# Eight-core transformer kernel: square roots straight from PSUM on ScalarE, halved last gathers, residual summed in PSUM, earlier own-weight loads, and zero products in TensorE's waits

### What is the reference?

```python
def second_block(x, ...):
    h = concatenate([meta, x])                      # 16 meta tokens ahead of 256
    z = rmsnorm(h, g_mix) @ w_in
    conv_val, conv_gate, rwkv_in, gate_logits = split(z)
    y_a = conformer_conv(conv_val, conv_gate, ...)  # conv, layer norm, silu, @ w_conv_out
    y_b = rwkv7_mix(rwkv_in, ...)                   # scan over time, group norm, bonus, gate, @ w_rwkv_out
    gate_a, gate_b = split(sigmoid(gate_logits))
    h = h + (gate_a * y_a + gate_b * y_b) @ w_o
    h = h + peer_ffn(rmsnorm(h, g_ffn), w_q, sub_keys, expert_u, expert_v)
    return rmsnorm(h, g_final)[:, 16:]

def rmsnorm(x, g):  return x * rsqrt(mean(x * x) + 1e-6) * g

def peer_ffn(x, w_q, sub_keys, expert_u, expert_v): # for each token:
    q = (x @ w_q).reshape(tokens, 8, 2, 128)
    s = einsum('thcd,hcnd->thcn', q, sub_keys)      # 2 x 128 scores for each of 8 heads
    e, best_s = the 16 best of the sums of the 16 best of each half
    gate = softmax(best_s)
    act = gelu(einsum('td,ted->te', x, expert_u[e]), approximate=False)
    return einsum('te,ted->td', gate * act, expert_v[e])
```

### What was edited?

- Mean, epsilon and root of the norms are one ScalarE activation that reads the sum in PSUM; VectorE's separate scaling goes. The residual is added in PSUM by TensorE (a product with the identity, accumulated with the turned output rows).
- Seven calls of `stay_warm` put 3, 4, 11, 3, 3, 3 and 4 products with a matrix of zeros in front of TensorE's waits, from the end of the recurrence to the query projection. Their results are never read.
- The second and third "out" pairs no longer wait for the end of the carries (`carry_sum`); each is issued when the pair ahead of it has landed.
- Of the last two gathered rows, the key halves (4 KB per partition) are fetched first and the value halves last. The selection matrices get their weights in one VectorE operation, and ScalarE scales one for each row behind its gelu.
- The first branch is multiplied by its gate before the group norm. The decays of the recurrence are formed by fewer VectorE operations; the meta tokens and one parameter table come in four pieces.

```diff
+        PARTED = PICKS - 2
+        parted_slot = lambda n: n - PARTED
         expert_of = room(PICKS).bitcast(U32)
+        half_of = room(2, PICKS - PARTED).bitcast(U32)
...
+        def value_wait(eng, n):
+            if n >= PARTED:
+                eng.wait_ge(row_landed[parted_slot(n)], 16 * (PICKS // SLOTS + 1))
+            else:
+                eng.wait_ge(row_landed[n % SLOTS], 16 * (n // SLOTS + 1))
+            return row_ring[:, n % SLOTS, D:2 * D]
...
-                if t == 14:
-                    sp.dma_start(second_sb, second).then_inc(second_loaded, 16)
+                if t in (13, 15, 17, 19):
+                    quarter = slice((t - 13) // 2 * N_SECOND // 4, ((t - 13) // 2 + 1) * N_SECOND // 4)
+                    sp.dma_start(second_sb[:, quarter], second[:, quarter]).then_inc(second_loaded, 16)
...
+            def behind_own(o):
+
+                s, turn = own_place[o]
+                sp.wait_ge(own_landed[s], 16 * turn)
...
-                if o == O["out"] + 1:
-
-                    sp.wait_ge(carry_sum, 4)
+                if o in (O["out"] + 1, O["out"] + 2):
+                    behind_own(o - 1)
                 if own_before(o) == O["branch"]:
 
+                    behind_own(o - 1)
                     sp.wait_ge(tm_sum, 8)
...
-            pool.dma_start(hx[:, :, N_META:FRAME], meta_t[:, :, N_META:FRAME], accum_op=ALU.add).then_inc(meta_added, 16)
+            for q in range(4):
+
+                pool.wait_ge(tiles_used, B_FFN + 36 + 6 * q)
+                pool.dma_start(hx[:, 2 * q:2 * q + 2, N_META:FRAME], meta_t[:, 2 * q:2 * q + 2, N_META:FRAME],
+                               accum_op=ALU.add).then_inc(meta_added, 16)
...
+            by_half = expert_uv.rearrange("e (h d) -> (e h) d", h=2)
+
+            def gather(n, half, signal):
+                if half is None:
+                    dst, table, index = row_ring[:, n % SLOTS, :], expert_uv, expert_of[:, n:n + 1]
+                else:
+                    dst, table = row_ring[:, n % SLOTS, half * D:(half + 1) * D], by_half
+                    index = half_of[:, half, n - PARTED:n - PARTED + 1]
+                pool.indirect_dma_start(dst, None, table, bass.IndirectOffsetOnAxis(ap=index, axis=0)).then_inc(row_landed[signal], 16)
+
+            for n in range(PARTED):
                 if n in (0, 8, 16):
                     pool.wait_ge(experts_known, n // 8 + 1)
                 if n >= SLOTS:
                     pool.wait_ge(values_used, n - SLOTS + 1)
-                pool.indirect_dma_start(row_ring[:, n % SLOTS, :], None, expert_uv,
-                                        bass.IndirectOffsetOnAxis(ap=expert_of[:, n:n + 1], axis=0)).then_inc(row_landed[n % SLOTS], 16)
+                gather(n, None, n % SLOTS)
+            pool.wait_ge(experts_known, 4)
+            for n in range(PARTED, PICKS):
+                pool.wait_ge(values_used, n - SLOTS + 1)
+                gather(n, 0, n % SLOTS)
+            for n in range(PARTED, PICKS):
+
+                pool.wait_ge(values_used, parted_slot(n) + PICKS - SLOTS + 1)
+                gather(n, 1, parted_slot(n))
...
+            def stay_warm(bank, n):
+
+                for _ in range(n):
+                    pe.matmul(psum[:, bank, 0:P], zeros[:], const("ident"), start=True, stop=True)
+
             def group_sum(src, bank):
                 for m in range(4):
                     mm = pe.matmul(psum[:, bank, m * TO:(m + 1) * TO], const("headones"), src[:, m, :], start=True, stop=True)
                 mm.then_inc(gn_sum, 1)
 
+            stay_warm(6, 3)
             pe.wait_ge(o_ready, 1)
             group_sum(o_all, 4)
+            stay_warm(6, 4)
             pe.wait_ge(gn_formed, GN_SQUARES)
             group_sum(gn_s, 5)
+            stay_warm(6, 11)
             pe.wait_ge(mid_ready, 1)
             for k in range(4, KD):
                 own_rows("branch", k, BRANCH_BANKS[1], branch[:, k, :], first=4)
 
 
             chunk = lambda v, k: v[:, k % 2, k // 2 * TO:(k // 2 + 1) * TO]
+            pe.matmul(psum[:, 7, 0:2 * P], const("ident"), hx[:, :, OWN:T2].rearrange("p (j h) t -> p h j t", h=2), start=True, stop=False,
+                      skip_group_check=True)
+            stay_warm(4, 3)
             pe.wait_ge(merged_ready, 2)
             turn_rows(merged_rows, 6, 0, 2).then_inc(rows_turned, 1)
+            stay_warm(4, 3)
             pe.wait_ge(turns_copied, MERGED_COPIED)
             for k in range(KD):
                 own_rows("out", k, 2, chunk(merged, k))
+            stay_warm(5, 3)
             pe.wait_ge(rows_copied, OUT_ROWS)
-            turn_rows(out_rows, 7, 0, 2).then_inc(rows_turned, 1)
+            for h in range(2):
+                mm = pe.matmul(psum[:, 7, h * P:(h + 1) * P], out_rows[:, h * P:(h + 1) * P], const("ident"), start=False, stop=True,
+                               skip_group_check=True)
+            mm.then_inc(rows_turned, 1)
             def scores(half):
 
                 for hg in range(HEAD_GROUPS):
@@ -1657,6 +1713,7 @@
                                        sub_keys[:, half, 2 * hg + c, :], start=True, stop=True)
                 mm.then_inc(tail_sum, 1)
 
+            stay_warm(5, 4)
             pe.wait_ge(hx_ready, X5_READY)
             for m in range(2 * KD):
                 own_rows("query", m, 6 + m // KD, x5_raw[:, m % KD, :])
...
-                row = row_wait(pe, i)[:, D:2 * D]
+                row = value_wait(pe, i)
...
-            step(dve.tensor_scalar(logdec, logdec, -float(np.exp(-0.5)), None, ALU.mult))
+            dve.memset(chunks(e_prev)[:, :, 0:1], 1.0)
             for m in range(4):
                 ins = dve.tensor_tensor_scan(cum[:, m, :], const("scanmask"), logdec[:, m, :], 0.0, ALU.mult, ALU.add)
-            step(ins)
-            dve.tensor_tensor(e_prev, cum, logdec, ALU.subtract)
-            dve.tensor_tensor(chunks(e_end), chunks(cum)[:, :, CH - 1:CH].to_broadcast([P, 4 * NCH, CH]), chunks(cum),
-                              ALU.subtract).then_inc(cums_ready, 1)
+            ins.then_inc(cums_ready, 1)
...
-            dve.tensor_tensor(kappa_end, k_new, e_end, ALU.mult).then_inc(kappa_ready, 1)
+            dve.wait_ge(cexp_ready, 3)
             dve.tensor_tensor(kappa, k_new, e_neg, ALU.mult).then_inc(kappa_ready, 1)
+            dve.wait_ge(kappa_ready, 1)
+            by_decay = chunk_decay.rearrange("p a c -> p (a c)").unsqueeze(2).to_broadcast([P, 4 * NCH, CH])
+            dve.tensor_tensor(chunks(kappa_end), chunks(kappa), by_decay, ALU.mult).then_inc(kappa_ready, 1)
...
+            dve.wait_ge(gate_sig, 1)
+            dve.wait_ge(own_used, O["branch"] + 2)
+            dve.tensor_tensor(part[:, 0, :], gates2[:, 0, :], psum[:, BRANCH_BANKS[0], 0:QUARTER], ALU.mult)
...
-            for b in range(2):
-                dve.wait_ge(own_used, O["branch"] + 2 * (b + 1))
-                ins = dve.tensor_tensor(part[:, b, :], gates2[:, b, :], psum[:, BRANCH_BANKS[b], 0:QUARTER], ALU.mult)
-            step(ins)
+            dve.wait_ge(own_used, O["branch"] + 4)
+            step(dve.tensor_tensor(part[:, 1, :], gates2[:, 1, :], psum[:, BRANCH_BANKS[1], 0:QUARTER], ALU.mult))
             dve.tensor_tensor(merged_rows, part[:, 0, :], part[:, 1, :], ALU.add).then_inc(merged_ready, 2)
             dve.wait_ge(rows_turned, MERGED_TURN)
             dve.tensor_copy(merged.rearrange("p a b -> p (a b)"), psum[:, 6, 0:2 * P]).then_inc(turns_copied, 1)
             dve.wait_ge(rows_turned, OUT_TURN)
-            by_chunk = lambda v: v.rearrange("p (j h) t -> p h j t", h=2)
-            dve.tensor_tensor(by_chunk(hx_own), psum[:, 7, 0:2 * P].rearrange("p (h j t) -> p h j t", h=2, j=4), by_chunk(hx[:, :, own]),
-                              ALU.add).then_inc(hx_ready, 1)
-            dve.wait_ge(hx_ready, HX_READY)
-            dve.tensor_tensor(x5_raw, hx_own, colv("ffn2").unsqueeze(2).to_broadcast([P, KD, TO]), ALU.mult).then_inc(hx_ready, 1)
-            dve.wait_ge(norm_sums, sums_done(5))
-            dve.tensor_scalar(rms_tok, psum[:, 4, 0:1], 1.0 / D, EPS, ALU.mult, ALU.add).then_inc(norm_mean, 1)
+            dve.tensor_tensor(x5_raw.rearrange("p (j h) t -> p h j t", h=2), psum[:, 7, 0:2 * P].rearrange("p (h j t) -> p h j t", h=2, j=4),
+                              colv("ffn2").rearrange("p (j h) -> p h j", h=2).unsqueeze(3).to_broadcast([P, 2, 4, TO]),
+                              ALU.mult).then_inc(hx_ready, 1)
...
+            dve.wait_ge(experts_known, 3)
+            step(dve.tensor_single_scalar(half_of[:, 0], expert_of[:, PARTED:PICKS], 1, ALU.logical_shift_left))
+            dve.tensor_single_scalar(half_of[:, 1], half_of[:, 0], 1, ALU.bitwise_or).then_inc(experts_known, 1)
...
-            def weigh(i):
-
-                dve.wait_ge(acts_done, i + 1)
-                dve.scalar_tensor_tensor(out=sel_rows[:, i, :], in0=const("eyetok"), scalar=acts[:, i:i + 1],
```

(102 more changed lines are left out.)

24 lines of the change are left out of this document (8 added, 16 removed).

### Where does the old version spend its time?

How to read it: one execution, slowest core, us unless ns; L and a number is a source line. 1 busy time by engine, 2 the same in 40 slices (tenths; PEclk the granted TensorE clock), 3 DMA queues, 4 the chain that set the end, 5 groups by cost and what they waited for, 6 DMA issues and landing times.

```text
span 669.0 us, 13634 instructions; the slowest of 8 cores (655.8 to 669.0 us)
## 1 busy us (share of the span) xinstructions
PE 545.1 (81%) x4975; PEld 456.1 (68%) x4975; DVE 430.9 (64%) x826; ACT 285.0 (43%) x528; POOL 71.6 (11%) x50
## 2 busy tenths in 40 slices
PE   6999999999897999999997899899988680333333
PEld 6997998869797999999986777698876350000000
DVE  3768865748785888888886777565364237544453
ACT  5556474647444555555565565432431011200101
POOL 0000000001000000000000000542020004345420
PEclk8999999999998999999997899999999595555555
DMA  7798724553685777656661244850929936999994
GB/s 200 218 306 211 181 87 127 150 165 70 181 214 174 234 238 228 187 190 189 190 190 64 63 129 173 264 192 30 273 93 307 334 114 194 332 336 338 342 334 143
DMA packets 30401, 133.50 MB, mean 200 GB/s; under 512 B 3312, under 2 KB 5872, under 8 KB 22656
## 3 DMA queue, kind: packets, MB, share of 16 engines
q1 hardware_dynamic: 24656, 98.09, 48.1%
q0 software_dynamic: 5680, 34.54, 16.0%
HBM read 132.49 MB, written 0.13 MB: 198 GB/s over the span
## 4 chain that ended last, share of the span: by engine, by line
PE 60%; DMA 18%; DVE 12%; issue 6%; ACT 3%; DVEq 0%; POOL 0%; ACTq 0%; SPq 0%; POOLq 0%
PE psum L836 17%; DMA big<-expert_uv,big 11%; PE psum L894 7%; PE psum L878 7%; PE psum L1346 5%; PE psum L1193 4%; PE psum L1140 3%; DMA ring<-w_ffn 3%; DMA ring<-w_in 2%; DVE w_lo L615 2%; PE psum L1429 2%; PE psum L850 1%; ACT w_hi L601 1%; PE psum L860 1%; PE psum L926 1%
## 5 line engine op out<-in xcount | busy, mean ns | idle before, releaser
L615 DVE TENSOR_TENSOR w_lo<-ring,w_hi 128x1024 fp32r<-128x1024 f32 x107 | 130.7, 1221 | 31.5 <-ACT w_hi L601 30.8
L601 ACT ACTIVATE w_hi<-ring 128x1024 fp32r<-128x1024 f32 x107 | 112.8, 1057 | 62.1 <-DVE big L2033 24.4
L836 PE MATMUL psum<-x_hi,w_hi 128*128 128x256 f32 (+1 forms) x368 | 105.9, 288 | 7.5 <-DVE w_lo L615 4.8
L836 PE MATMUL psum<-x_lo,w_hi 128*128 128x256 f32 (+1 forms) x368 | 105.2, 286 | 0.0
L836 PE MATMUL psum<-x_hi,w_lo 128*128 128x256 f32 (+1 forms) x368 | 105.1, 286 | 0.0
L1699 PE MATMUL psum<-big 128*32 128x256 f32 x256 | 34.4, 631 | 77.8 <-DVE big L2443 77.8
L1699 PEld LDWEIGHTS psum<-big 128*32 128x32 f32 x256 | 7.6, 142 | 104.0 <-issue 104.0
L836 PEld LDWEIGHTS psum<-x_hi,w_hi 128*128 128x128 f32 x368 | 70.9, 193 | 10.5 <-issue 9.7
L836 PEld LDWEIGHTS psum<-x_lo,w_hi 128*128 128x128 f32 x368 | 70.6, 192 | 0.7
L836 PEld LDWEIGHTS psum<-x_hi,w_lo 128*128 128x128 f32 x368 | 70.9, 193 | 0.0
L2451 DVE SCALAR_TENSOR_TENSOR big<-big 128x1024 f32<-128x1024 f32 x32 | 39.2, 1227 | 48.2 <-DMA big<-expert_uv,big 48.0
(11 more groups left out here) (376 smaller groups left out, 1043.6 us busy)
## 6 DMA issues: line engine op xcount, KB each, us to landing
ring<-w_ffn SPq DMA_DIRECT2D x66, 512.0 KB, 4.4
ring<-w_in SPq DMA_DIRECT2D x33, 512.0 KB, 4.4
own_late<-w_own SPq DMA_DIRECT2D x14, 1024.0 KB, 12.6
big<-w_own SPq DMA_DIRECT2D x13, 1024.0 KB, 8.6
big<-w_cmp SPq DMA_DIRECT2D x8, 512.0 KB, 7.9
ring<-w_out SPq DMA_DIRECT2D x8, 512.0 KB, 4.1
big<-w_rg SPq DMA_DIRECT2D x8, 320.0 KB, 5.4
hx<-x_t SPq DMA_DIRECT2D x2, 512.0 KB, 7.6
```

Of the source, the lines that this page charges most:

```text
L601: act.activation(w_hi[:, n % RING, :], ring[:, n % RING, :], ACT.Copy).then_inc(high_ready, 1)
L615: eng.tensor_tensor(w_lo[:, n % RING, :], ring[:, n % RING, :], w_hi[:, n % RING, :].bitcast(F32), ALU.subtract).then_inc(low_ready2 if n ...
L836: mm = pe.matmul(dst, w[:, slot, k * P:(k + 1) * P], x[:, k, t0:t0 + width], start=(n == 0), stop=(n == 3 * len(chunks) - 1))
```

### What were the times without the change?

| | |
|---|---|
| time, median of 3 runs | 670.04 us (669.61 to 676.07) |
| the profiled execution's own time | 670.6 us |
| its span, core 5 (slowest; all cores 655.8 to 669.0) | 669.0 us |
| PE, DVE, ACT, POOL busy, share of the span | 81%, 64%, 43%, 11% |
| DMA: q1 hardware_dynamic, q0 software_dynamic | 98.09 MB, 34.54 MB |
| chain that ended last, by engine | PE 60%, DMA 18%, DVE 12%, issue 6%, ACT 3% |
| DMA of the gathered rows in that chain | 11% |

### Faster or slower?

New time over old: 0.9879, so faster.

The changed kernel took 663.92 us (median of 4 runs, 662.12 to 667.34) beside 670.14 us for the kernel before: ratio 0.9879, 95% interval 0.983 to 0.9928, faster by 1.2%. Measured a second time, beside the experiments, it took 661.54 us against 670.48 us, ratio 0.9868 (0.9834 to 0.9902). The forecast was 661.0 us.

What follows compares the result with a forecast made beforehand. The prediction took TensorE to bound most of the kernel, and transfers the gathers. Its savings of 4 + 1.2 + 2.7 + 1, about 9 us, led to a forecast of 661.0 us, range 656.0 to 667.0.

Steps and rivals of the forecast that it cites:

- The clock: Between recurrence and query projection, zero products keep TensorE's clock high: worth about 5.3 us, counted as 4 us.
- The hops: In the chain from recurrence to query projection, fewer hops (gate product, group norm, residual) take off 1.2 us.
- The weight pairs: Before the query products, two 1 MB out pairs, about 3 us each, move into idle transfer time; otherwise query weights are held back.
- The end: Behind the last gather landing, value halves landing last save 1.0 us of products and 1.7 us of dot and weighing: 2.7 us.
- Decays and roots elsewhere: Outside the chain and the gathers' end, these may give 1 us, as most hide behind TensorE.
- The slow case: Clock stays low in the chain: zero products overrun gaps by some 6 us, transfers slow by 5 us, ending near 674 us.

### Why the prediction came close in time and missed in its parts

The kernel fell by 6.2 us (8.1 us by the ratio 0.9879), and the main cause is the shortened serial chain between the recurrence and the query projection. Its edits alone (group norm's root read from PSUM by ScalarE, first gate product ahead, residual added in PSUM by TensorE) brought the kernel before from 667.63 to 663.98 us; the ratio, 0.9932, makes it 4.5 us (2.8 to 6.2). Second come the other roots, 2.3 us alone (ratio 0.9966, 0.5 to 4.1 us, so the order of the first two is likely and not certain), and third a parameter table and the meta tokens moved in pieces, 1.9 us alone (ratio 0.9971). Their sum, 8.7 us, is close to the whole change's gain when it was measured again, 8.9 us (661.54 beside 670.48); its two ratios are 0.9868 and 0.9879, and the three parts' ratios add up to 0.9869. The sum is arithmetic of separate runs, not a proof that nothing overlaps: with the 2.3 us that the trace gives to the halved gathers it would be 11.0 us, without the moved transfers the changed kernel kept ratio 0.9895, and the 2.7 us by which weight tile 48 was then late shrank to 0.7 us at the first gather.

The profiles of the two kernels alone seem to say something else: the last sum of the recurrence came 4.7 us earlier (514.3 to 509.6 us), and the way from there to the first gather was only some 2 us shorter. But that last sum moves between executions and chips: in the kernel with nothing but the chain's edits, all of which act behind it, it came at 511.7 us, 2.6 us before that of the kernel before. The length of the chain is steadier. From last sum to turned query the median core took 27.7, 29.7 and 29.8 us in the three kernels with the old chain, and 25.2 to 25.5 us in the three with the new one and no zero products.

- **The clock (4 us from zero products): missed.** The prediction counted two group sums, branch and out products at full clock through products with a matrix of zeros in TensorE's waits, and nothing behind them. The first half is right: 0.87, 1.93 and 3.66 us instead of 1.90, 3.68 and 5.02, and from last sum to residual 15.7 us with zero products against 18.7 without (the out products took 3.66 us on the median core without them too). But without them the kernel's ratio to the kernel before was 0.9872, with them 0.9868 and 0.9879. The 3.0 us were given back, 3.8 us, in the query products. There TensorE ran out of instructions on five of eight cores for 1.5 to 3.4 us: a 16 KB instruction block, which is counted on the same 16 DMA engines as the weights, came late, on the slowest core after 8.8 us with the engines 96.5% busy with weights, and the clock then fell to 0.58. That the stall is a wait for this block is well shown: no semaphore wait stands there, and on all 28 cores that stalled in five kernels the products came again 1.3 to 1.6 us after the block had landed. That the stall is what gave the gain back is seen within the changed kernel: its three cores without a stall took 21.8 to 25.1 us from last sum to turned query, its five with one 25.4 to 30.7, and the median core without zero products 25.2. With whole last gathers and zero products only four cores stalled, and the median core took 23.4 us, so the loss is not the same in every kernel. That the block waited behind the weights, and was not asked for late, is not shown: that the stall grew to 4.2 us on the slowest core where two weight pairs were loaded later fits it, but on a core without a stall the same block moved in 0.94 us while weights took 98.5% of the engines.
- **The hops (1.2 us): mis-sized.** The prediction counted the engine hops that fall away (gate product, group norm, residual) and nothing else; these edits measured 4.5 us alone. Some 1.5 us of that, the out products at full clock, it had put down to the zero products. Beside the hops saved, the residual's product runs in a wait in which TensorE idled, right behind the branch products: TensorE was busy all of three microseconds, the granted clock came back to 1.00 before the out products, and those took 3.69 us instead of 5.02 us or more. With the old chain the half clock lasted 17 to 21 us between the last sum and the first gather on the median core, with the new hops alone 11 us. The Trainium skill, "TensorE: Matmul & The Clock Gate", section "What's actually happening", says that the low clock is the default and activity releases it; the windows of that run agree: 0.50 across the gaps, 0.81 and then 1.00 behind the stretch without a gap. Which of the three edits carries how much was not separated.
- **The weight pairs (loaded earlier, else they hold the query products back): missed in the time.** With two pairs held back as before, the changed kernel took 662.05 us beside 661.54 us. It loses 2 us in the query products, but not in the time, as far as two ratios known to some 2 us can tell.
- **The end (2.7 us, value halves landing last): right in mechanism and nearly in size, by the trace.** From the last gathered bytes to the last operation the median core took 6.7 us before, 3.8 after, and 6.1 with whole last gathers alone put back, so 2.3 us are the halves' and 0.6 us the shorter root and weighing. In the timed runs putting them back cost 0.3 to 0.4%, with overlapping intervals, so the times alone do not show it.
- **"Decays and roots elsewhere", 1 us: mis-sized and misplaced.** The roots alone gave 2.3 us; in the trace 1.2 us appear in the first block between two weight tiles. The decays gave nothing in the trace: from the split of weight tile 48 to the last sum of the recurrence the median core took 306.7 us with the roots alone and 306.8 us with roots, decays and chain edits. They had no run of their own.
- **The first block's transfers: not seen at all.** The prediction had named no part of the diff that acts before the recurrence save the roots, though the profile's chain had waits of 6.57 and 10.26 us for weight tiles there, next to an 896 KB and a 774 KB transfer. Broken up, and the meta tokens moved later, they gave 4.0 us at tile 48 and 1.9 us in the time (ratio 0.9971).
- **The slow case (31 zero products at the low clock, about 674 us): not met.** Between last sum and first gather the median core had the low clock for 3.4 us, against 17.4 before. By its own terms (9 us less the 4 of the clock, then 6 and 5 us more) it comes to about 676 us, not 674.

So the forecast of 661.0 us came close by luck: 4 us too much for the zero products stood against some 3 us too little for the chain's edits and 1 us too little for the roots, with 2 us of transfers unforeseen.

### To carry to other kernels

A serial chain whose waits let TensorE's clock fall costs twice, by each hop and by every product behind it at half pace; useful work moved into those waits, such as a residual as one more product into PSUM, was part of a gain of 4.5 us, while empty products there won 3.0 us and lost 3.8 us behind. An idle time called "issue" in the middle of a group of products, at the same product on most cores, with one 16 KB packet of the instruction queue in it, points to a late instruction block; it is worth a look where products are made denser. A gain at an early tile is not a gain in the time: 4.0 us at weight tile 48 were 1.9 us at the end. And a stage ahead of the edit can move by 2.6 us between two executions, so a part is judged by a run of its own beside the kernel before.

### What did the runs show of the hardware?

- TensorE stood still for up to 4.2 us in the middle of a group of products, without a semaphore wait in the trace, on 28 of the 40 cores in the five profiles with zero products, and at that place on none of the six readable cores of the kernel that leaves only them out. Products came again 1.3 to 1.6 us after a 16 KB instruction block had landed, on all 28.
- The gathers of 33.5 MB per core took 102.9 to 104.3 us from first issue to last landing in all but one of the kernels (105.7 us in the first profile of the changed one), whatever was done to them or ahead of them.
